# Two reorderings, one merged start: the projection by halves, the activation ahead of the copy, one count for all first loads

## What was changed

It has three parts.

1. In the experts ScalarE does `silu_step(k)` ahead of `copy_turned(k-1)`.
2. The output projection uses `project_half`, as the input projection does: half 10 for all three tiles, then 11, 12 and 13. Each column piece counts on `out_mm` for the three tiles when its second half is done, so tile i is complete at 6 l + 3 + i + 1. All 14 halves now use the three slots of `d_ring` in turn through both layers. ScalarE splits halves 10 and 11 in the last two turns of its loop, and 12 and 13 after the parts of the turned output; VectorE makes the rests of 10 and 11 after its loop and those of 12 and 13 after the input rests. The slot of the first w_out piece is released after three counts instead of six.
3. At the start the condition vectors are counted with the constants and x, and the bias becomes the fourth of eight loads in `load_params`. ScalarE, VectorE and TensorE wait for all five first loads, TensorE for all eight parameter loads as well.

```diff
@@ gpsimd
             def load_params(l):
+                if l == 0:
+                    pool.wait_ge(pads_cleared, 2)
                 src = [(lam_in[:, :, :], ...), (subln[:, :], ...), (qk_gain[:, :, :], ...),
+                       (bada[0:12, :], b_ada[l].rearrange("(j n) -> j n", n=512)),
                        (cache_a[:, 0, :], ...), ...
-            pool.dma_start(cond_raw[:, 0, :], ...).then_inc(cond_loaded, 16)
-            pool.dma_start(cond_raw[:, 1, :], ...).then_inc(cond_loaded, 16)
-            pool.wait_ge(pads_cleared, 2)
-            pool.dma_start(bada[0:12, :], ...).then_inc(bada_loaded, 16)
             pool.dma_start(cst[:, :], consts).then_inc(first_loaded, 16)
+            pool.dma_start(cond_raw[:, 0, :], ...).then_inc(first_loaded, 16)
+            pool.dma_start(cond_raw[:, 1, :], ...).then_inc(first_loaded, 16)
             pool.dma_start(x[:, 0, :], x_prompt[0]).then_inc(first_loaded, 16)
@@ scalar
             def split_proj_weight(l, h):
+                g = PROJ_HALVES * l + h
...
-                if h == PROJ_HALVES - 1:
-                    act.wait_ge(s_mm, UNITS * (l + 1))
-                elif h >= 3:
...
+                if g >= 3:
+                    lb, hb = divmod(g - 3, PROJ_HALVES)
+                    if hb % 2 == 0:
+                        act.wait_ge(proj_half_used, PROJ_HALVES // 2 * lb + hb // 2 + 1)
+                    elif hb < 10:
+                        act.wait_ge(qkv_mm, 15 * lb + 3 * (hb // 2) + 3)
                     else:
+                        act.wait_ge(out_mm, 6 * lb + 3 * ((hb - 10) // 2) + 3)
...
-            act.wait_ge(cond_loaded, 32)
+            act.wait_ge(first_loaded, 80)
...
-                    if v >= UNITS - 3:
-                        split_proj_weight(l, 10 + v - (UNITS - 3))
+                    if v >= UNITS - 1:
+                        split_proj_weight(l, 10 + v - (UNITS - 1))
                 for i in range(NT): ...            # the turned output
+                split_proj_weight(l, 12)
+                split_proj_weight(l, 13)
...
                     for k in range(len(steps) + 1):
+                        if k < len(steps):
+                            silu_step(k)
                         if k:
                             copy_turned(k - 1)
-                        if k < len(steps):
-                            silu_step(k)
@@ vector
-                    if v >= UNITS - 1:
-                        weight_rest(*proj_half(l, 10 + v - (UNITS - 1))[1:])
+                weight_rest(*proj_half(l, 10)[1:])
+                weight_rest(*proj_half(l, 11)[1:])
                 for i in range(NT): ...            # input_rest
+                weight_rest(*proj_half(l, 12)[1:])
+                weight_rest(*proj_half(l, 13)[1:])
...
                 residual(l, 0, lambda i: ps[:, 2 * i:2 * i + 2, :],
-                         lambda i: dve.wait_ge(out_mm, 6 * l + 2 * i + 2))
+                         lambda i: dve.wait_ge(out_mm, 6 * l + 3 + i + 1))
@@ tensor
+            pe.wait_ge(first_loaded, 80)
             pe.wait_ge(silu_done, 1)
-            pe.wait_ge(first_loaded, 48)
+            pe.wait_ge(params_loaded, 128)
...
                 pe.wait_ge(input_lo, ACT_PARTS * l + 14)
-                pe.wait_ge(weight_lo, WEIGHT_PARTS * l + PROJ_HALVES)
-                for i in range(NT):
-                    t = slice(P * i, P * i + P)
-                    for n in range(2):
-                        for kc in range(KD):
-                            _, _, lo, hi = proj_half(l, 10 + 2 * n + kc // 4)
-                            c = slice(512 * (kc % 4), 512 * (kc % 4) + 512)
-                            ins = split_products(ps[:, 2 * i + n, :], ...)
-                        ins.then_inc(out_mm, 1)
+                for h in range(10, PROJ_HALVES):
+                    project_half(l, h, [2 * i + (h - 10) // 2 for i in range(NT)], lambda i: None, out_mm)
```

More of the change, by code:

```diff
@@ L262, in build @@
         proj_w_hi = d_ring_parts
-        out_w_hi = scratch_parts[:, 0:2048]
         proj_in_hi = scratch_parts[:, 5632:8704].rearrange("p (k t) -> p k t", k=KD)
@@ L301, in build @@
         first_loaded = sem("first_loaded")
-        cond_loaded = sem("cond_loaded")
-        bada_loaded = sem("bada_loaded")
         params_loaded = sem("params_loaded")
@@ L401, in build @@
                 src = w_out[l].rearrange("(k p) n -> p k n", p=P)[:, :, 512 * n:512 * n + 512]
-                gu_plan.append((("w", src, 512), (out_mm, 6 * l + 6)))
+                gu_plan.append((("w", src, 512), (out_mm, 6 * l + 3 * n + 3)))
             if l == 0:
@@ L436, in proj_half @@
             c0 = 4 * w * (h % 2)
-            hi = out_w_hi if h == PROJ_HALVES - 1 else proj_w_hi[:, h % 3, 0:4 * w]
-            return k, gu_ring[:, gu_slot[k], c0:c0 + 4 * w], gu_ring_parts[:, gu_slot[k], c0:c0 + 4 * w], hi
+            return (k, gu_ring[:, gu_slot[k], c0:c0 + 4 * w], gu_ring_parts[:, gu_slot[k], c0:c0 + 4 * w],
+                    proj_w_hi[:, (PROJ_HALVES * l + h) % 3, 0:4 * w])
         def ffn_part(q):
@@ L564, in _ @@
             pool.memset(bada[:, :], 0.0).then_inc(pads_cleared, 1)
-            pool.dma_start(cond_raw[:, 0, :], c_ctx.rearrange("(p k) -> p k", k=KD)).then_inc(cond_loaded, 16)
-            pool.dma_start(cond_raw[:, 1, :], c[0].rearrange("(p k) -> p k", k=KD)).then_inc(cond_loaded, 16)
-            pool.wait_ge(pads_cleared, 2)
-            pool.dma_start(bada[0:12, :], b_ada[0].rearrange("(j n) -> j n", n=512)).then_inc(bada_loaded, 16)
             pool.dma_start(cst[:, :], consts).then_inc(first_loaded, 16)
+            pool.dma_start(cond_raw[:, 0, :], c_ctx.rearrange("(p k) -> p k", k=KD)).then_inc(first_loaded, 16)
+            pool.dma_start(cond_raw[:, 1, :], c[0].rearrange("(p k) -> p k", k=KD)).then_inc(first_loaded, 16)
             pool.dma_start(x[:, 0, :], x_prompt[0]).then_inc(first_loaded, 16)
@@ L591, in _ @@
                     pool.wait_ge(ada_mm, 12)
-                    pool.dma_start(bada[0:12, :], b_ada[1].rearrange("(j n) -> j n", n=512)).then_inc(bada_loaded, 16)
                     load_params(1)
@@ L736, in _ @@
                 split_proj_weight(l, 2)
-                act.wait_ge(params_loaded, 112 * (l + 1))
+                act.wait_ge(params_loaded, 128 * (l + 1))
                 act.wait_ge(lam_sums, l + 1)
@@ L962, in lam @@
             def lam(l):
-                dve.wait_ge(params_loaded, 112 * (l + 1))
+                dve.wait_ge(params_loaded, 128 * (l + 1))
                 for a in range(2):
@@ L1067, in _ @@
             link(dve.memset(var_in[:, :], 1.0))
-            dve.wait_ge(first_loaded, 48)
+            dve.wait_ge(first_loaded, 80)
             for l in range(DEPTH):
@@ L1491, in down @@
                 return ins
+            pe.wait_ge(first_loaded, 80)
             pe.wait_ge(silu_done, 1)
-            pe.wait_ge(first_loaded, 48)
+            pe.wait_ge(params_loaded, 128)
             for l in range(DEPTH):
                 k0 = first_gu[l]
-                pe.wait_ge(bada_loaded, 16 * (l + 1))
+                if l:
+                    pe.wait_ge(params_loaded, 128 * (l + 1))
                 for j in range(4):
@@ L1502, in _ @@
                 pe.wait_ge(input_lo, ACT_PARTS * l + 8)
-                pe.wait_ge(params_loaded, 112 * (l + 1))
                 for n, gs in enumerate(QT_AFTER):
```

7 lines of the change are left out of this document (removed).

## The computation

```python
for l in range(DEPTH):                     # DEPTH = 2
    sh1, sc1, g1, sh2, sc2, g2 = split(silu(cond) @ w_ada[l] + b_ada[l], 6)
    h = x * (1 + sc1) + sh1
    q, k, v = project_heads(h @ w_in[l])   # differential and grouped-query heads
    mix = concat(diff_attention, gqa_attention) @ w_out[l]
    x = layer_norm(ALPHA * x + g1 * mix)
    h = x * (1 + sc2) + sh2
    if l == 0:
        y = (silu(h @ wg) * (h @ wu)) @ wd             # dense, width 2816
    else:
        gates = top2_softmax(h @ w_router)             # 8 experts
        y = sum_e gates[e] * (silu(h @ wg[e]) * (h @ wu[e])) @ wd[e]
    x = layer_norm(ALPHA * x + g2 * y)
```

## Where the time went without the edit

| | |
|---|---|
| median of three runs | 2226.09 us |
| the profiled execution | 2224.23 us |
| its span, first to last instruction | 2222.4 us |
| TensorE busy | 1802.3 us, 81% |
| VectorE, ScalarE, GpSimd busy | 585.2, 391.1, 53.0 us |
| mean granted clock of TensorE | 0.879 |
| share of TensorE in the chain that ended last | 70% |
| moved by DMA | 403.32 MB, 181 GB/s |

### Profiler output for the unedited kernel

How to read it: one execution, slowest core, us unless ns; L and a number is a source line. 1 busy time by engine, 2 the same in 40 slices (tenths; PEclk the granted TensorE clock), 3 DMA queues, 4 the chain that set the end, 5 groups by cost and what they waited for, 6 DMA issues and landing times.

```text
span 2222.4 us, 22546 instructions
## 1 busy us (share of the span) xinstructions
PE 1802.3 (81%) x8823; PEld 1006.8 (45%) x8824; DVE 585.2 (26%) x1076; ACT 391.1 (18%) x781; POOL 53.0 (2%) x77
## 2 busy tenths in 40 slices
PE   4978879999969778777679956458997679999782
PEld 1754657888837535562234422223342234444321
DVE  1445654333255445541010011010001020000104
ACT  2323404232214234021010000000001010000100
POOL 1010010000000100000000000000000000000000
PEclk8988789999989888878889987678998789999896
DMA  9144341343251343226956749894544963344292
GB/s 324 57 148 154 127 141 65 131 140 127 95 203 62 126 152 114 106 84 218 390 191 227 265 158 389 310 389 147 207 165 145 388 236 114 130 158 150 83 365 75
DMA packets 198915, 403.32 MB, mean 181 GB/s; under 512 B 10872, under 2 KB 51832, under 8 KB 198688
## 3 DMA queue, kind: packets, MB, share of 16 engines
q1 hardware_dynamic: 195280, 389.06, 48.8%
q0 software_dynamic: 3408, 11.34, 1.5%
HBM read 397.48 MB, written 2.88 MB: 180 GB/s over the span
## 4 chain that ended last, share of the span: by engine, by line
PE 70%; DVE 9%; issue 8%; DMA 8%; SPq 2%; ACT 1%; POOL 1%; DVEq 0%; ACTq 0%; POOLq 0%
PE ps L1365 21%; PE ps L1649 14%; PE ps L1693 7%; PE ps L1660 5%; PE ps L1654 5%; DMA d_ring<-in_w_moe_up 3%; DMA qkv<-in_w_moe_up 3%; PE ps L1322 2%; PE ps L1737 2%; PE ps L1700 2%; PE ps L1457 2%; PE ps L1706 2%; PE ps L1435 1%; PE ps L1422 1%; SPq L499 1%
## 5 line engine op out<-in xcount | busy, mean ns | idle before, releaser
L1282 DVE TENSOR_TENSOR scratch<-scratch,ps 128x256 f32<-128x256 f32 (+2 forms) x92 | 34.3, 373 | 900.0 <-ACT scratch L821 900.0
L1660 PE MATMUL ps<-gu_ring,hT 128*32 128x256 f32 x960 | 85.0, 495 | 117.7 <-issue 65.7
L1365 PE MATMUL ps<-d_ring_parts,scratch_parts 128*128 128x512 f32 (+1 forms) x444 | 172.1, 388 | 7.9 <-issue 5.0
L1649 PE MATMUL ps<-gu_ring,hT 128*128 128x512 f32 x384 | 173.6, 596 | 0.0
L828 ACT ACTIVATE cst<-ps 128x256 f32<-128x256 f32 (+1 forms) x92 | 31.8, 346 | 573.6 <-PE ps L1676 573.6
L1365 PE MATMUL ps<-gu_ring_parts,scratch_parts 128*128 128x512 f32 (+1 forms) x336 | 128.9, 384 | 0.0
L1365 PE MATMUL ps<-d_ring_parts,hT_parts 128*128 128x512 f32 (+1 forms) x312 | 119.4, 383 | 0.0
L1654 PE MATMUL ps<-gu_ring,hT 128*64 128x512 f32 x288 | 75.9, 677 | 53.6 <-DVE hT L1262 31.8
L1660 PEld LDWEIGHTS ps<-gu_ring,hT 128*32 128x32 f32 x960 | 33.9, 136 | 166.1 <-issue 118.8
L1649 PEld LDWEIGHTS ps<-gu_ring,hT 128*128 128x128 f32 x384 | 70.1, 190 | 82.9 <-issue 82.9
L1365 PE MATMUL ps<-gu_ring_parts,o_parts 128*128 128x512 f32 x264 | 104.2, 395 | 0.0
(11 more groups left out here) (276 smaller groups left out, 2686.4 us busy)
## 6 DMA issues: line engine op xcount, KB each, us to landing
gu_ring<-in_w_ada SPq DMA_DIRECT2D x48, 1024.0 KB, 7.6
gu_ring<-in_w_moe_gate SPq DMA_DIRECT2D x96, 512.0 KB, 6.9
gu_ring<-in_w_moe_up SPq DMA_DIRECT2D x96, 512.0 KB, 8.0
gu_ring<-in_w_moe_down SPq DMA_DIRECT2D x96, 512.0 KB, 7.5
d_ring<-in_w_moe_gate SPq DMA_DIRECT2D x48, 512.0 KB, 10.7
d_ring<-in_w_moe_up SPq DMA_DIRECT2D x48, 512.0 KB, 11.6
d_ring<-in_w_moe_down SPq DMA_DIRECT2D x48, 512.0 KB, 8.7
gu_ring<-in_w_in SPq DMA_DIRECT2D x16, 1024.0 KB, 7.4
```

Source lines behind the costliest of these rows:

```text
L1282: dve.tensor_tensor(hid_e[0:rows, k % 2, 0:f], hid_e[0:rows, k % 2, 0:f], ps[0:rows, 6 + k % 2, f:2 * f], ALU.mult).then_inc(hid_ready, 1 ...
L1365: ins = pe.matmul(out, a, w, start=(start and n == 0), stop=(stop and n == 2))
L1649: ins = pe.matmul(ps[:, bank, :].rearrange("p (a f) -> p a f", a=2), hT[:, kc, P * g:P * g + P], wt[:, :, FC * h:FC * h + FC], start=st, s ...
L1660: ins = pe.matmul(ps[32 * j:32 * j + 32, bank, 0:FC].rearrange("p (a f) -> p a f", a=2), hT[:, kc, P * ng:P * ng + 32], wt[:, :, P * j:P * ...
```

## On the chip

Run time went up by 3.8%.

The changed kernel takes 2310.54 us, the median of four runs (2306.44 to 2313.49), against 2225.45 for the kernel before (four runs): 85 us more. The ratio is 1.0375, with a 95% interval of 1.0357 to 1.0392. The range on record, 2294 to 2348, holds it; the predicted 2317 was 6.5 us too high.

The account below looks back on a forecast made before the run. TensorE was taken to bound the long experts, weights the short ones. Terms 69 + 18.4 + 4.5 = 92 us on 2224.2 gave 2316 for the profiled execution, 2318 against the median; predicted 2317, range 2294 to 2348.

Parts of the forecast that it names:

- What bounds the kernel: Experts: TensorE bounds the three long ones, weight loads the five short ones, where TensorE time counts much less.
- a full wait: Experts, 128-row step: down_of waits for silu_step and then the copy, 1.01 to 1.14 us, taken as 1.05.
- the short form: Long experts, 32-token tail steps: 5 activations and 6 copies each in two experts, 22 in all, 0.10 us less each.
- two of five waits as exposed: Short experts: of 25 waits of 0.85 or 1.05 us, two of five lengthen the kernel, 9.3 us.
- (b): Short experts: all 25 waits exposed, since late releases delay all later transfers; 14 us more, 2332; chance 0.11.
- The residuals in a row: Behind each layer's output projection: three residuals of 8.23 us follow each other, TensorE waits for all; +10.8 us a layer.
- The earlier end of the attention: Each layer: splits leaving the loops bring the last copy_o 3.6 us forward; the projection starts 1.6 us earlier.
- the idle ahead of the projection: Between last copy_o and projection: two weight rests of 2.2 us, then six input rests of 0.71; start 277.3 against 278.91.
- the saving: Start: of TensorE's 6.8 us later start, 1.9 are free before the second w_ada piece, which may run faster; 4.5 taken.
- (a): Long experts: waits sink TensorE's clock, high because it never pauses, to 0.83; +109 us, about 2427; chance 0.10.
- (c): Experts: silu_step no longer behind a copy, saving up to 0.38 us in 84 steps, 32 us; 2217; chance 0.02.
- (d): Experts: the copy's lateness is mostly absorbed by slack, costing under a third, 20 us; 2269; chance 0.03.

Follow-up runs that it names:

- part 2 alone: Kernel before with only the change's output-projection edits, without the swapped calls or first-load edits: 2248.26 us, ratio 1.0105.
- The run with the rests back in the loop: Against part 2 alone, VectorE makes the rests of halves 10 and 11 in the last two turns of its loop: 2240.35 us, ratio 1.0069.
- the last run above: Against the late splits, TensorE makes one of four expansions behind the projection ahead of its wait for the residuals: 2217.41 us, ratio 0.9962.
- the run with three more activations: Kernel before with the swapped ScalarE calls, plus three unused 40-column activations between silu_step and copy_turned in each step but the first: 2306.49 us, ratio 1.0370.
- the late splits: Kernel before with the change's later weight splits and rests, projection kept tile by tile: 2219.98 us, ratio 0.9977.

## Afterwards

### Why the prediction was right, and where its terms were off

**What bounds the kernel** held. In the long experts what held up TensorE held up the end; the short ones took little.

**Part 1** was put at 69 us and measured 59.0 alone, 58.9 in the changed kernel. The mechanism, the count and the queue behind silu_step were as stated: 84 new waits, all but the first of each expert marked as ended by the copy. The length of a full wait was right: the steps with a group on both sides grew by 1.02 us each, the lower end of the sum (1.01), because the copy does start 0.10 us before the activation's end. I took 1.05. In the rows above it is 1177.20 + 0.38 - 1177.48 = 0.10 us. The Trainium skill (ScalarE: Activation LUTs, "What ACT_TABLE_LOAD costs") puts the overlap of neighbouring activations at about 93 ns, and the trace agrees. The term that was mis-sized is the short form. I took 0.10 us off for each short activation or copy; the steps that have one grew by 0.71 to 0.79, and those with the 64-token tail, which I had priced in full, by 0.72 to 0.89. A copy behind a short activation starts 0.17 us after it instead of 0.28; the 32-column down_of had started only 0.11 ahead of the activation instead of 0.20 (1136.09 - 1135.98 in the time line before); and its group of matmuls shows no cost of a new start, 1.93 us before and after, where the 128-row one has 3.70 for 3.60. This makes 52.6 us in the long experts in place of 59.8.

In the short experts I counted two of five waits as exposed, 9.3 us. They grew by 6.2 in all, and the kernel by 4.7 when they were changed alone: a little over one in five. Rival (b), all 25, is out.

**Part 2** was put at 18.4 and measured 23.4 alone, and 21.9 between the attention of layer 0 and the first expert, a bit above its upper bound of 22 by the first. The residuals in a row cost 11.0 us a layer (19.34 us of idle in place of 8.38), where 10.8 were said. The earlier end of the attention gave 1.9 in place of 1.6: in the run with part 2 alone the last output was copied 3.4 us earlier and not 3.6, and the six input rests took 3.6 us and not 4.3. The step that failed is the idle ahead of the projection. Missing from the sum was the projection itself: +1.6 us a layer, since its first matmuls ran at a lower granted clock behind 5.15 us of idle, while I had let the idle cost only its own length. The run with the rests back in the loop took it away. Another 1.3 us came in the gather ahead of the experts (23.6 us in place of 22.3), also in the run with part 2 alone; the last run above, whose projection starts like the one before, has 23.5 too, so this is not shown to be part 2's.

**Part 3** was put at 4.5 and measured 6.8. The first matmul came at 24.76 as worked out. The step that failed is the saving: I let 1.9 us of the wait be free because the second piece of w_ada was waited for before, and more be won by a faster second piece. It was won there (the second piece started 5.6 us late, and took 3.12 in place of 3.64; the third, at 38.38 against 33.63, was 4.8 late), and lost by the fourth, which took 2.61 us, where before the same work at 40.02 took 1.92, and by the two matmuls behind it, 1.92 in place of 1.02. So 6.5 us arrived at the projection. I had priced four pieces by what the second one does. From there to the end of the attention the delay grew to 7.9; why is not shown.

**The rivals.** (a) The clock did not fall in the long experts: 0.95, 0.96 and 0.99 before and after, with TensorE idle some 0.7 us in each step, and not with 1.12 us either. So the reason given in (a) for the high clock, that TensorE never pauses, does not hold. The rule quoted from the Trainium skill (TensorE: Matmul & The Clock Gate, "A second HAM failure mode: psum-queue depth-cycling") did not set in here. The clock was lower behind the longer idle ahead of the projection, but a long idle is not its only cause: where the kernel before turns its output the clock was 0.54, and the longest idle in the 10 us ahead was 1.49 us. (b) fell as said. (c) fell: silu_step waits for gate_up as before, and no step of a long expert became shorter. (d) fell, since there is no slack, as the run with three more activations shows.

The errors lay on both sides: in the account by marks 10 us too much in part 1, and 3.5 too little each in part 2 and in the start with the first attention. That they nearly cancelled is luck. It leaves 3 us: 2312.89 for the profiled execution, where 2316 was forecast. The rest of the 6.5 is that this execution lay 2.35 us above the median, where that of the kernel before lay 1.86 below, less the 1 us by which 2317 is under the sum.

### What to carry to other kernels

An engine's queue is a promise of order: before two operations on it are swapped, write down what each waits for and who waits for each; an operation that is ready early, put behind one that is ready late, passes the whole lateness on to its own reader, once for each turn of the loop. When work is reordered so that pieces complete together at the end instead of one by one, the consumer's queue behind it is the price, even if the producer takes exactly as long. And the useful piece of a change that is slower as a whole may be worth taking out alone: the late splits here made the kernel 0.23% faster, once the order of the tiles was left as it was.

### What was not expected of the hardware

- TensorE's granted clock stood pauses of 0.75 and of 1.12 us, one in each step of 8 to 12 us, without falling (0.95 to 0.99), but a single idle of 5.15 us ahead of a dense stretch brought the next 12 us to 0.86, and cost 1.6 us more than itself; an idle of 2.95 us did not (1.00). Yet at the end of the kernel before's attention, in small pieces with idles of up to 1.49 us, it was 0.54.
- Three activations of 40 columns, of 0.23 us each, added only 0.12 us each in a row (0.37 us in each step of the long experts), as their starts lay that far apart.
